# Prompt attention: scale and sign carried by the queries, and the bias of the exponential taken straight from a reduction

### Which function is being tuned?

```python
HEAD_DIM = 64

def _masked_softmax(s, mask):
    s = jnp.where(mask, s, -jnp.inf)
    m = jnp.max(s, axis=-1, keepdims=True)
    m = jnp.where(jnp.isfinite(m), m, 0.0)
    p = jnp.exp(s - m)
    return p / jnp.maximum(jnp.sum(p, axis=-1, keepdims=True), 1e-30)

def _nsa_compressed(q, qpos, k_c, v_c):
    ...
    s = jnp.einsum('btgrd,bngd->btgrn', qg, k_c).astype(jnp.float32) * (HEAD_DIM ** -0.5)
    end = jnp.arange(nc) * CMP_STRIDE + (CMP_BLOCK - 1)
    mask = (end[None, :] <= qpos[:, None])[None, :, None, None, :]
    p = _masked_softmax(s, mask)
```

### What was edited?

The copy that brings the transposed queries out of PSUM multiplies them by minus the scale. The scores then come out negated and scaled, the masks add plus 1e30 where they added minus 1e30, and VectorE takes the minimum of a row, which is the bias of the exponential as it stands. The instruction that bounded the maximum and multiplied it by minus the scale is gone, with the semaphore step between the two. Its bound at -1e20, which kept a row without any visible key at zero, is now a 32nd column of the compressed branch's mask: it holds 1e20, and the scores and the minimum of that branch go over 32 columns where they went over 31.

```diff
-    c['causal'] = np.where(i[None] <= i[:, None], 0, NEG)
+    c['causal'] = np.where(i[None] <= i[:, None], 0, -NEG)
...
-        cm[:, t] = np.where((np.arange(32) * SEG + 2 * SEG - 1)[None] <= (t * P + i)[:, None], 0, NEG)
+        cm[:, t] = np.where((np.arange(32) * SEG + 2 * SEG - 1)[None] <= (t * P + i)[:, None], 0, -NEG)
+        cm[:, t, NCP] = 1e20
...
-                    act.done(e, f"tq{t}{i}", nc.scalar.activation(QT[:, i, :, t * P:(t + 1) * P], bk(TURNS, 4), ACT.Copy))
+                    act.done(e, f"tq{t}{i}", nc.scalar.activation(QT[:, i, :, t * P:(t + 1) * P], bk(TURNS, 4), ACT.Copy, scale=-SCALE))
...
+    def columns(u):
+        return NSEGP if units[u][1] == 0 else keys(u)
...
-    mx = sb(scope, "mx", [P, DEEP, 2])
+    mx = sb(scope, "mx", [P, DEEP])
...
-                    nc.scalar.activation(Pr[:, u % DEEP, 0:n], sbank(u)[:, 0:n], ACT.Exp, scale=SCALE, bias=mx[:, u % DEEP, 1:2],
+                    nc.scalar.activation(Pr[:, u % DEEP, 0:n], sbank(u)[:, 0:n], ACT.Exp, scale=-1.0, bias=mx[:, u % DEEP:u % DEEP + 1],
...
-                g, r, n = h // R, h % R, keys(u)
+                g, r, n = h // R, h % R, columns(u)
...
-                    n = keys(u)
+                    n = columns(u)
                     e.wait_ge(score, u + 1)
-                    link(nc.vector.tensor_reduce(mx[:, u % DEEP, 0:1], sbank(u)[:, 0:n], AX.X, ALU.max))
-                    nc.vector.tensor_scalar(mx[:, u % DEEP, 1:2], mx[:, u % DEEP, 0:1], -1e20, -SCALE, ALU.max, ALU.mult).then_inc(shift, 1)
+                    nc.vector.tensor_reduce(mx[:, u % DEEP:u % DEEP + 1], sbank(u)[:, 0:n], AX.X, ALU.min).then_inc(shift, 1)
```

### What does the profiler show before the change?

The page is one execution under the profiler, slowest core; times in us unless marked ns, Lnnn a source line. Parts: engine busy times, 40 slices in busy tenths (PEclk is TensorE's granted clock), DMA queues, the critical chain, the costliest instruction groups (busy, mean ns, idle before and its releaser), DMA issues. The chain is left out here.

```text
span 2352.5 us, 35237 instructions
## 1 busy us (share of the span) xinstructions
PE 2021.6 (86%) x11656; PEld 1392.0 (59%) x11656; DVE 1044.9 (44%) x2704; ACT 844.9 (36%) x1918; POOL 492.0 (21%) x776
## 2 busy tenths in 40 slices
PE   6999957988868999996969998688888699999967
PEld 3644446778756666664336444567777476666643
DVE  2164265467533454443122543655665344444422
ACT  2211103334335665551222112133344356555502
POOL 0110001223243433420001100012232443444100
PEclk9999966889979999997989999678999799999989
DMA  5453010000058867953044521100000777788331
GB/s 184 152 173 106 27 42 23 1 1 10 1 132 194 197 180 177 200 144 111 11 156 154 197 72 39 29 15 1 10 1 7 174 194 175 184 199 195 95 121 40
DMA packets 173052, 242.57 MB, mean 103 GB/s; under 512 B 50714, under 2 KB 132282, under 8 KB 172192
## 3 DMA queue, kind: packets, MB, share of 16 engines
q1 hardware_dynamic: 143328, 146.81, 23.3%
q0 software_dynamic: 29536, 93.43, 14.4%
HBM read 223.23 MB, written 25.50 MB: 106 GB/s over the span
## 5 line engine op out<-in xcount | busy, mean ns | idle before, releaser
L609 PE MATMUL bank<-W,hT 128*128 128x512 f32 (+3 forms) x1152 | 447.4, 539 | 13.6 <-DMA W<-in_w_in 9.3
L609 PEld LDWEIGHTS bank<-W,hT 128*128 128x128 f32 x1152 | 216.5, 194 | 202.7 <-issue 172.5
L978 PE MATMUL bank<-XT,W 128*128 128x256 f32 (+1 forms) x768 | 248.7, 459 | 0.0
L1035 POOL DMA_DIRECT2D PS<-in_cache_nsa_kv x256 | 150.6, 588 | 268.4 <-issue 221.2
L1264 ACT ACTIVATE Pr<-bank,mx 128x31 f32<-128x31 f32 (+4 forms) x192 | 85.6, 446 | 305.1 <-DVE mx L1459 295.7
L1035 POOL DMA_DIRECT2D SHARED<-in_cache_nsa_kv x256 | 151.1, 591 | 198.2 <-DVE RP L948 87.5
L1231 POOL TENSOR_TENSOR work<-UP,SHARED 128x512 f32<-128x512 f32 x56 | 73.3, 1312 | 545.0 <-DVE UP L1531 425.0
L960 PE MATMUL bank<-CF,RP 128*128 128x128 f32 x1024 | 148.3, 293 | 38.3 <-ACT XT L967 24.5
L978 PEld LDWEIGHTS bank<-XT,W 128*128 128x128 f32 x768 | 134.7, 190 | 64.3 <-issue 47.0
L967 ACT ACTIVATE XT<-bank 128x512 f32<-128x512 f32 x256 | 140.2, 597 | 56.6 <-PE bank L960 56.1
L960 PEld LDWEIGHTS bank<-CF,RP 128*128 128x128 f32 x1024 | 126.9, 152 | 46.0 <-DVE RP L948 43.3
(11 more groups left out here) (435 smaller groups left out, 3563.3 us busy)
## 6 DMA issues: line engine op xcount, KB each, us to landing
SHARED<-in_cache_nsa_kv SPq DMA_DIRECT2D x256, 128.0 KB, 4.6
SHARED<-in_cache_nsa_kv POOLq DMA_DIRECT2D x256, 128.0 KB, 4.2
PS<-in_cache_nsa_kv POOLq DMA_DIRECT2D x256, 128.0 KB, 4.5
PS<-in_cache_nsa_kv SPq DMA_DIRECT2D x256, 128.0 KB, 4.9
W<-in_w_in SPq DMA_DIRECT2D x48, 512.0 KB, 3.7
XS<-scratch_conv_p POOLq DMA_DIRECT2D x24, 384.0 KB, 4.5
PW<-in_state_nsa_win SPq DMA_DIRECT2D x16, 512.0 KB, 3.8
Wo<-in_w_out SPq DMA_DIRECT2D x4, 2048.0 KB, 12.1
```

The source lines that it names most:

```text
L609: return nc.tensor.matmul(bk((c * NTILE + t) % BANKS)[:, 0:b - a], hT[:, k, t * P:(t + 1) * P], W[:, k // 2, k % 2, 0:b - a], start=(k == ...
L978: mm = nc_(self.v).tensor.matmul(out, self.v['W1'][:, kv, s, :], seg[:, s], start=(s == 0), stop=(s == SEG // PAIRS - 1))
L1035: e.dma_start(where[side * HD:(side + 1) * HD, slot, :, :], A['cache_nsa_kv'][l, page].rearrange("(p r) a g d -> p r (a g d)", r=PAIRS)[:, ...
```

### What were the times without the change?

| what | value |
|---|---|
| measured time, median of 3 | 2347.95 us (2346.02 to 2353.54) |
| the profiled execution's own time | 2353.77 us |
| its span in the profile | 2352.5 us |
| TensorE (PE) busy | 2021.6 us, 86% |
| VectorE (DVE) busy | 1044.9 us, 44% |
| ScalarE (ACT) busy | 844.9 us, 36% |
| GpSimd (POOL) busy | 492.0 us, 21% |
| row maximum, L1458, 192 times | 74.8 us busy, mean 389 ns |
| exponential, L1264, 192 times | 85.6 us busy, mean 446 ns; 305.1 us of idle time before it, 295.7 of them until L1459 |

### What was predicted before the run?

TensorE was taken to bound prompt attention, able to gain only from its idle time. 7.6 us at the transposes, less stops that give nothing, plus about 2 us in the delta-rule solve made about 8 us: 2340 us, range 2331 to 2349.

### What happened to the run time?

New time over old: 0.9946, so faster.

The kernel took 2332.73 us with the change (median of 6 runs, 2330.64 to 2339.44) against 2348.18 us before (6 runs): a ratio of 0.9946, 95% interval 0.9927 to 0.9965. By the two ratios it is faster by 8 to 13 us; single runs of the kernel before lie up to 14 us to either side of their median.

A forecast was written before the change was run, and what follows sets the result against it.

The forecast's parts named there:

- the shortening at 0.18 us a unit: Chain from scores to exponential in prompt attention: without the multiply the exponential can start about 0.18 us sooner, in 192 units.
- 42 stops of TensorE at the transposes: Prompt attention: 43.4 us idle in 42 waits for the copy after an exponential; at 0.18 us each, 7.6 us, some giving nothing.
- stops in the delta-rule solve behind VectorE: Delta-rule solve in prompt attention: a few TensorE stops behind VectorE get shorter, about 2 us.
- the 35 us of shorter chains: All 192 units of prompt attention: 35 us of shortening, most hidden because TensorE has other work meanwhile.
- about 8 us: Whole kernel: sum of the shortened TensorE stops, about 8 us, since the stage's end moves everything behind it.
- the clock only as a way to end slower: Prompt attention: a granted clock below 0.89 and 0.93; one point less costs about 5 us, three leave about 2355; slower 0.07.

### Why was the prediction right, and what part the clock had?

The prediction was 2340 us, 2331 to 2349; the kernel took 2332.73 us, and 2334.14 us when timed again.

The main cause: one small VectorE instruction, with the semaphore step before it, is gone from the chain from scores to exponential, and TensorE, which waits for that chain before the transposes, stands idle for less time. With that instruction alone put back, and all else of the change kept, the kernel took 2345.9 us against 2346.5 us before (ratio 1.0011, 0.9985 to 1.0036), and TensorE's idle time in the two stages of prompt attention was 104.0 us, as before (103.9), where the change has 97.6.

- The prediction put the shortening at 0.18 us a unit (one tile of queries, one branch, one head). Right: from the reduction's start to the exponential's it was 0.78 us and is 0.60.
- It counted 42 stops of TensorE at the transposes at 0.18 us, 7.6 us less those that end on something else. Right in mechanism, and near in size. Added up by unit, the stops of 17 units of each layer shrank, by 7.3 us in the two layers together: many by a step (1.20 to 1.02 us), some by more (2.73 to 2.44). Some did not move, like one of 2.10 us behind two table loads of 1.28 us. Others grew by 1.9 us, so the waits for the copy, which the profile lists without the shortest, fell by 4.7 us in all (43.4 to 38.7). With two multiplies in the chain these waits were 51.0 us.
- It gave about 2 us to stops in the delta-rule solve behind VectorE. This term was mis-sized: TensorE's four largest waits for VectorE in a layer fell only from 7.1 to 6.9 us. Idle time in the stages fell by 6.3 us, so 1.6 us lie outside the waits for the copy, but most of it in other waits for ScalarE.
- It said that most of the 35 us of shorter chains is hidden behind other work of TensorE. Right: 6.3 us of idle time were saved.
- It summed this up to about 8 us, and had the clock only as a way to end slower. At an equal clock the sum is close. Each timed run has its mean granted clock on record: at 0.916 the change took 2332.7 us (6 runs) and the kernel before 2341.1 us (4), at 0.914 it took 2337.1 us (3) and 2343.6 us (5). Over all runs, span times clock, an estimate of the time with the lower clock taken out, fell by 7.3 us, 1.0 us to either side (2142.1 to 2134.9, 56 and 18 runs).

The rest goes with the clock, and may be luck. The average of the 18 runs is 9.9 us below that of the 56; less 7.3 us, some 2.6 us are left for the clock. Its mean was 0.9139 before and 0.9147 with the change, a rise of 0.0008 with an interval of 0.0012 to either side, so it is not shown that the change raises it. The first six runs of each kernel lay further apart than usual: their medians differ by 15 us, those of the later runs by 11 us. The two profiles overstate it, too: TensorE's busy time in the two stages fell by 10.7 us for the same instructions, and the time at the lower level of the clock, 1.2 GHz, added up from the trace's clock records, fell from 149.2 to 125.3 us; but the profile before was taken in a run at 0.910, one of its lowest, and the one after at 0.916.

That TensorE's stops bear on its clock is shown by larger steps. A kernel that kept the long chain and gave TensorE idle transposes to do in its stops cut the idle time by 17.7 us; its clock in the stages went from 0.88 to 0.91 and 0.94, its mean over 12 runs was 0.919 against 0.913 without the transposes, and it took 2338.14 us against 2346.5 us before (ratio 0.9964, 0.9944 to 0.9985), although TensorE did more. With two multiplies in the chain the idle time grew by 8.1 us, the mean clock fell from 0.914 to 0.910, and the time rose to 2362.23 us against 2344.85 us.

The Trainium skill (TensorE: Matmul & The Clock Gate, Terms) puts the cost of the lower clock at half of the time spent there. The trace agrees in size: in the first layer's stage 59.4 us of it where there were 76.0, 16.6 us less, went with 6.9 us less busy time. The same page of the Trainium skill (What's actually happening) says that the clock goes by how busy the engine has been of late. The filled stops agree, with 0.91 and 0.94 against 0.88.

Two other causes are set aside. The other parts of the change did nothing that can be measured, as the time with the multiply put back shows. VectorE's own time was not it either: TensorE's waits for VectorE hardly changed (7.1 and 6.9 us in each layer), and with an instruction of that size beside the chain, read by nobody, TensorE's idle time in the stages was 96.0 us, against 97.6 with the change and 103.9 before. That instruction overlapped with the one ahead of it and gave VectorE back only 6.5 of its 14.9 us a layer, so by itself it would not settle it.

What stays open is whether the change raises the clock at all in a usual run. The kernel with that unread instruction has the same short chain, and its 12 runs had a mean clock of 0.912, no higher than the kernel before.

### What carries over to other kernels?

- When an engine works in a fixed order with others in a chain beside it, an instruction off that chain is worth its length times the stops that end on it, not times the times it runs; look at each stop, since some end on another engine's work, and some hang on the chain of the units ahead too.
- Where TensorE is the bound and stops often, its granted clock moves the time as well: compare runs of equal clock before a gain of this size is put down to a change. Work that nobody reads, put into the stops, showed that the clock goes with them.
- With single runs up to 14 us to either side of the median, six runs were too few to size a gain of 10 us, and one profile of each kernel was too few to size the clock. Single stops in a profile repeat far better than total times.

### What did the runs show of the hardware?

Most stop lengths repeat from layer to layer and from run to run: stops of 2.44 and 1.02 us with the change were 2.43 and 1.01 us in another profile of it. The clock does not. Some 85 to 110 us into the stage the same program had 0.81 in one layer and 1.00 in the other. The kernel after, the two layers:

```profile
450.06:475.06 25.00, 23.20 (x204) 20.38 (x203) 14.55 (x37) 9.69 (x35) 8.41 (x11) 1.00 0.00 1
1604.00:1629.00 25.00, 24.16 (x171) 20.68 (x170) 12.56 (x34) 9.08 (x32) 7.27 (x11) 0.81 0.00 1
```

In equal time TensorE got through 204 instructions at its full clock of 2.4 GHz, and 171 where it was at 1.2 GHz for part of it. With the multiply put back, both layers had the lower clock there (0.82 and 0.81).

A lower clock does not always cost time. In the kernel before, the 9.6 us that end with one of the stops at the transposes had a clock of 0.85 in the first layer and 1.00 in the second. Beside an equal stop of 1.29 us, TensorE was busy for 7.85 us and stopped at the end for 0.48, or busy for 6.72 us and stopped for 1.61; both stretches last 9.62 us, since the last stop ends on ScalarE:

```profile
440.00:449.62 9.62, 7.85 (x49) 5.95 (x49) 7.30 (x21) 5.63 (x14) 0.72 (x1) 0.85 0.01 2
1603.51:1613.13 9.62, 6.72 (x50) 5.09 (x49) 7.29 (x21) 5.62 (x14) 0.72 (x1) 1.00 0.01 2
```

```profile
449.62 0.39 PE L1326 MATMUL bank<-CF,Pr 128*31 128x128 f32 x1 [0.48 <-ACT PT L1278]
...
1613.13 0.27 PE L1326 MATMUL bank<-CF,Pr 128*31 128x128 f32 x1 [1.61 <-ACT PT L1278]
```

So busy time and idle time trade against each other, and neither alone sizes a change.

No stop at the transposes was longer than 2.74 us in the kernels with and without the multiply; the clock fell all the same, and whether it fell at a given place differed between two passes over the same instructions.
